# Key and query projections of the two dilated head groups by seven block products in place of eight

**Profile.** One profiled execution on the slowest core, in us unless ns is written; L12 is line 12 of the kernel. 1 busy time (PEld: TensorE's weight loads), 2 busy tenths in 40 slices (PEclk: granted clock), 3 DMA queues, 4 the chain that ended last, 5 costly groups with the idle time before them and its releaser, 6 DMA issues.

```text
span 3002.6 us, 44433 instructions; the slowest of 8 cores (2989.0 to 3002.6 us)
## 1 busy us (share of the span) xinstructions
PE 2945.4 (98%) x18424; PEld 1734.7 (58%) x18424; DVE 1673.6 (56%) x2857; ACT 970.4 (32%) x1874; POOL 198.7 (7%) x377
## 2 busy tenths in 40 slices
PE   7999999999999999999999999999999999999998
PEld 4777755565557448458457444464475485484443
DVE  3544312313486667667566556567576576675545
ACT  3555313314533221221221245414212212212335
POOL 0000000000000000000001010000000000001000
PEclk9999999999999999999999999999999999999999
DMA  9423432222164554554445657784545445546452
GB/s 199 138 102 111 78 64 41 44 52 47 37 179 85 92 91 74 101 85 81 89 85 92 112 100 164 218 193 77 90 74 99 84 84 93 91 79 113 92 98 113
DMA packets 105116, 295.56 MB, mean 98 GB/s; under 512 B 35665, under 2 KB 39505, under 8 KB 98129
## 3 DMA queue, kind: packets, MB, share of 16 engines
q0 software_dynamic: 54224, 196.24, 37.8%
q1 hardware_dynamic: 43010, 85.78, 8.7%
q10 hardware_dynamic: 7680, 10.68, 1.1%
HBM read 461.42 MB, written 27.46 MB: 163 GB/s over the span
## 4 chain that ended last, share of the span: by engine, by line
PE 84%; DMA 5%; DVE 5%; ACT 4%; issue 2%; SPq 0%; POOL 0%; DVEq 0%; ACTq 0%; POOLq 0%
PE bank L1204 33%; PE bank L936 16%; PE bank L917 15%; PE bank L1245 13%; PE bank L974 2%; DMA ring<-wd 1%; DMA ring<-wi 1%; ACT xnb L1479 1%; DVE xnb L2096 1%; DMA xb<-xs 1%; PE bank L1268 1%; PE bank L1097 1%; PE bank L1076 1%; PE bank L1068 1%; DMA h<-xs 1%
## 5 line engine op out<-in xcount | busy, mean ns | idle before, releaser
L917 PE MATMUL bank<-xa,ring 128*128 128x512 bf16 (+1 forms) x2304 | 404.7, 332 | 2.1 <-DMA ring<-wi 2.1
L1204 PE MATMUL bank<-A,ring 128*128 128x512 bf16 x1344 | 317.5, 379 | 0.0
L917 PEld LDWEIGHTS bank<-xa,ring 128*128 128x128 bf16 x2304 | 222.1, 98 | 149.3 <-DMA ring<-wi 2.4
L936 PE MATMUL bank<-ring,hr 128*128 128x512 bf16 x1152 | 265.5, 380 | 0.0
L1204 PE MATMUL bank<-hr,ring 128*128 128x512 bf16 x1008 | 245.0, 379 | 0.0
L1204 PEld LDWEIGHTS bank<-A,ring 128*128 128x128 bf16 x1344 | 131.5, 98 | 158.5
L936 PEld LDWEIGHTS bank<-ring,hr 128*128 128x128 bf16 x1152 | 112.6, 98 | 132.6 <-issue 1.6
L1733 DVE TENSOR_TENSOR h<-bank,h 128x512 f32<-128x512 f32 x224 | 150.1, 686 | 38.5 <-DMA h<-xs 13.8
L936 PE MATMUL bank<-ring,xa 128*128 128x512 bf16 x744 | 167.1, 379 | 1.8 <-DVE xa L1302 1.8
L1204 PEld LDWEIGHTS bank<-hr,ring 128*128 128x128 bf16 x1008 | 98.7, 98 | 118.9
L1204 PE MATMUL bank<-hr,w4q 128*128 128x512 bf16 x672 | 158.8, 379 | 0.0
(11 more groups left out here) (203 smaller groups left out, 4835.4 us busy)
## 6 DMA issues: line engine op xcount, KB each, us to landing
ring<-wg POOLq DMA_DIRECT2D x88, 512.0 KB, 6.8
ring<-wu POOLq DMA_DIRECT2D x88, 512.0 KB, 6.8
ring<-wd POOLq DMA_DIRECT2D x88, 512.0 KB, 7.0
xb<-xs SPq DMA_DIRECT2D x32, 1024.0 KB, 5.0
ring<-wi POOLq DMA_DIRECT2D x40, 512.0 KB, 8.5
ring<-wo POOLq DMA_DIRECT2D x32, 512.0 KB, 10.8
ring<-wl POOLq DMA_DIRECT2D x32, 512.0 KB, 13.2
out<-yb SPq DMA_DIRECT2D x15, 1024.0 KB, 5.1
```

The source lines that it names most:

```text
L917: inst = nc.tensor.matmul(dst, lhs(k), rhs(k), start=(k == 0), stop=(k == KC - 1))
L936: inst = nc.tensor.matmul(dst, lhs(k), slots_n[SLOT[c]][:, kk, :], start=(n == 0 and kk == 0 and not begun), stop=(n == len(cs) - 1 and kk ...
L1204: inst = nc.tensor.matmul(dst, w_[:, kk, :], rhs, start=(m in (4, 3) and kk == 0), stop=(m not in (4, 3) and kk == 7), skip_group_check=True)
```

**Old kernel.**

| what | value |
|---|---|
| time, median of 3 runs | 3004.91 us (3004.4 to 3007.62) |
| time of the profiled execution | 3004.38 us |
| its span, slowest core (3) | 3002.6 us |
| spans of the eight cores | 2989.0 to 3002.6 us |
| TensorE matmul busy | 2945.4 us, 98% |
| VectorE busy | 1673.6 us, 56% |
| ScalarE busy | 970.4 us, 32% |
| granted TensorE clock, mean | 0.997 to 0.999 |

**Task.**

```python
def reference(x, p, rel_bias, norm_mix_g, w_in, ...):
    h = x                                              # (2, 8192, 2048)
    xn = rms_norm(h, norm_mix_g[i])
    proj = xn @ w_in[i]                                # (B,S,5120): pool 512 | q 1536 | k 1536 | v 1536
    y_pool = pool_mixer(u_pool, pool_w[i], pool_scale[i])
    y_attn = dilated_mixture_attention(q, k, v, rel_bias)   # 12 heads of 128, three groups of four heads,
                                                            # (window, dilation) = (128,1), (512,4), (2048,16)
    h = h + jnp.concatenate([y_pool, y_attn], axis=-1) @ w_out[i]
    hn = rms_norm(h, norm_ffn_g[i])
    h = h + (jax.nn.silu(hn @ w_gate[i]) * (hn @ w_up[i])) @ w_down[i]     # D_FF = 5632
    gate = jax.nn.sigmoid(rms_norm(h, norm_ple_g[i]) @ w_ple_gate[i])
    h = h + gate * (p[i] @ w_ple_proj[i])
    return rms_norm(h, final_norm_g)
```

**Modification.** For six of the eight (head, pair of token groups) combinations of each group, the keys and queries of two 512-token groups are computed as one 2 x 2 block matrix product: token groups left and right, channel halves low and high, key and query weights as the two output blocks. It takes seven products of eight matmuls (`KP`) in place of four fills of sixteen. VectorE makes five sums of token blocks (`XS`, two halves each, kept from head to head while the pair stays the same) and five sums of weight blocks for each head (`KW`). ScalarE copies parts out of PSUM, VectorE seeds and joins them. The heads take pairs (0 and 1), (1), (1 and 0), (0); the pair that a head leaves out is computed by fills as before. The sums of tokens and weights lie in ring slots 6 to 11 and in regions free at the time, so that the weights of these two groups go through slots 0 to 5. The items' scores and transposes take banks 4, 5 and 6 (transposes the two halves of bank 6), and banks 0 to 3 go to the products.

```diff
+HEADS = []
+XSUM = {}
+PAIRS = ((0, 1), (1,), (1, 0), (0,))
+PRODUCTS = (4, 3, 2, 1, 5, 7, 6)
+EIGHT = FILL / 2
+
+
+def head_weights(g, j, T):
+
+    for op, lag in enumerate((-1.2, 0.3, 1.0, 2.2, 3.7) if len(PAIRS[j]) > 1 else (-5.0, 0.1, 0.8, 2.2, 3.7)):
+        at(T + lag, "KW", g, j, op)
+
+
+def head_pair(g, j, pair, T):
+
+    before = HEADS[-1] if HEADS else None
+    HEADS.append((g, j, pair))
+    for n, m in enumerate(PRODUCTS):
+        if m in (4, 3, 1, 7, 6) and (g, j, pair, m) not in XSUM:
+            if before[:2] == (g, j):
+                for half in range(2):
+                    at(T - 7 * EIGHT + {4: 5.4, 3: 7.3, 1: 9.2, 7: 12.8, 6: 16.2}[m] + 1.25 * half, "XS", g, j, pair, m, half)
+                XSUM[(g, j, pair, m)] = (g, j, pair, m)
+            else:
+                assert before[2] == pair
+                XSUM[(g, j, pair, m)] = XSUM[before + (m,)]
+    for m in PRODUCTS:
+        T = fill(T, EIGHT, "KP", g, j, pair, m)
+    at(T + 0.9, "KQ", g, j, pair)
+    return T
...
+        for n, m in enumerate((4, 3, 1, 7, 6) if g == 1 else (7, 6)):
+            for half in range(2):
+                at(1.3 * half + (t + 45 + 2.6 * n if g == 1 else t + 17 * FILL + 2.5 + 2.6 * n), "XS", g, 0, 0, m, half)
+            XSUM[(g, 0, 0, m)] = (g, 0, 0, m)
         for idx in range(20 if g == 1 else 17):
             t = fill(t, FILL, "V", g, idx)
         seg.append(((g, -1), start, t))
         for j in range(4):
             start = t
-            for c in range(5):
-                t = fill(t, FILL if c or g == 1 else 1.6, "K", g, j, c)
-            for c in range(1, 5):
-                t = fill(t, FILL, "Q", g, j, c)
+            t = fill(t, FILL if g == 1 else 1.6, "K", g, j, 0)
+            pairs = PAIRS[j]
+            if len(pairs) == 1:
+                for kind in ("K", "Q"):
+                    for c in range(2):
+                        t = fill(t, FILL, kind, g, j, 1 + 2 * (1 - pairs[0]) + c)
+            head_weights(g, j, t)
+            for n, pair in enumerate(pairs):
+                t = head_pair(g, j, pair, t)
...
+    if k == "XS":
+        return [("KX", i) for i in {4: (2, 3), 3: (4, 5)}.get(step[4], ())]
+    if k == "KW":
+        return [("K",) + step[1:3], ("Q",) + step[1:3], ("KX", 1)]
+    if k == "KP":
+        own = {3: ["K"], 5: ["K", "Q"], 4: ["Q"], 2: ["Q"]}.get(step[4], [])
+        return [(x,) + step[1:3] for x in own] + [("KX", i) for i in range(6)]
...
+    if k == "KX":
+        return [6 + c[1]]
+    if k in ("V", "K", "Q") and c[1] < 2:
+        return range(6)
...
-            where = (3 if two else 5, 0, 512)
+            where = (4 if two else 5, 0, 512)
         elif k == "T":
             two = ITEMS[s[1]][0] != 2 and s[1] // 2 % 2
-            where = (4 if two else 6, 0, 256)
+            where = (6, 256, 512) if two else (6, 0, 256)
...
+        XT_ = {m: sb(f"xs{m}", [128, 8, 512], BF16, o)
+               for m, o in ((4, RING + 8 * 4096), (3, RING + 10 * 4096), (1, R + 20 * K1))}
+        XL_ = {(g, m): sb(f"xs{m}_{g}", [128, 8, 512], BF16, o)
+               for g, m, o in ((1, 7, KQ0 + 18432), (1, 6, KQ0 + 26624), (0, 7, R), (0, 6, R + 8 * K1))}
+        kt12, kt21 = (sb(n, [128, 512], F32, RING + 6 * 4096 + o) for n, o in (("kt12", 0), ("kt21", 2048)))
+        KWS = {m: sb(f"kw{m}", [128, 8, 128], BF16, o)
+               for m, o in ((1, RING + 7 * 4096), (6, RING + 7 * 4096 + 2048), (7, R + 64768))}
...
+            def product_head(s):
+
+                _, g, j, pair, m = s
+                q = (g, j, pair)
+                if m in (4, 3):
+                    have(("Q" if m == 4 else "K", g, j))
+                    free(s)
+                elif m == 2:
+                    pe.wait_ge(kq_parted, (q, "s4"))
+                    pe.wait_ge(kw_summed, (g, j, 1))
+                elif m == 1:
+                    pe.wait_ge(kq_seeded, q)
+                    pe.wait_ge(kw_summed, (g, j, 2))
+                elif m == 5:
+                    pe.wait_ge(kw_summed, (g, j, 4))
+                elif m == 7:
+                    pe.wait_ge(kq_parted, (q, "D"))
+                    pe.wait_ge(kw_summed, (g, j, 3))
+                else:
+                    pe.wait_ge(kq_parted, (q, "D"))
+                    pe.wait_ge(kw_summed, (g, j, 0))
+                if m not in (2, 5):
+                    pe.wait_ge(x_summed, XSUM[(g, j, pair, m)] + (1,))
+                lhs = KWS[m] if m in KWS else wpart(g, j, *{2: (1, 0), 3: (0, 0), 4: (1, 1), 5: (0, 1)}[m])
+                rhs = xpart(0, 0, pair) if m == 2 else xpart(1, 1, pair) if m == 5 else xsum(g, m)
+                for k in range(8):
+                    inst = nc.tensor.matmul(psum(s), lhs[:, k, :], rhs[:, k, :], start=(m in (3, 4) and k == 0),
+                                            stop=(m not in (3, 4) and k == 7), skip_group_check=True)
+                inst.then_inc(filled.sem, filled.tick(s))
...
+        def part_head(q, m):
+
+            g, j, pair = q
+            n = HEADS.index(q)
+            src = psum(("KP",) + q + (6 if m == "end" else m,))
+            if m in (4, 2, 1, 5):
+                act.wait_ge(filled, ("KP",) + q + (m,))
+            if m == 4:
+                if n == 0:
+                    act.wait_ge(filled, ORDER[LASTUSE[SLOT_BEFORE[("KX", 0)]]])
+                else:
+                    act.wait_ge(kq_parted, (HEADS[n - 1], "q22"))
+                nc.scalar.copy(kt21[:], src).then_inc(kq_parted.sem, kq_parted.tick((q, "s4")))
+            elif m == 2:
+                act.wait_ge(kq_seeded, q)
+                nc.scalar.copy(kt21[:], src).then_inc(kq_parted.sem, kq_parted.tick((q, "c21")))
+                wait_kq(act, g, j)
+                dst, src = by_block(QT[j % 2], g, 0, 2 * pair + 1, src)
+                nc.scalar.activation(dst, src, AF.Copy, scale=-QSCALE).then_inc(kq_parted.sem, kq_parted.tick((q, "q21")))
+            elif m == 1:
+                free(("KD",) + q, act)
+                nc.scalar.copy(psum(("KD",) + q), src).then_inc(kq_parted.sem, kq_parted.tick((q, "D")))
+            elif m == 5:
+                if n > 0:
+                    act.wait_ge(kq_joined, (HEADS[n - 1], 11))
+                nc.scalar.copy(kt12[:], src).then_inc(kq_parted.sem, kq_parted.tick((q, "c12")))
+            elif m == "end":
+                act.wait_ge(kq_joined, (q, 22))
+                dst, src = by_block(QT[j % 2], g, 0, 2 * pair + 2, kt21[:])
+                nc.scalar.activation(dst, src, AF.Copy, scale=-QSCALE).then_inc(kq_parted.sem, kq_parted.tick((q, "q22")))
...
+        def join_head(q, m):
+
+            g, j, pair = q
+            src = psum(("KP",) + q + (m,))
+            if m in (3, 5, 7, 6):
+                dve.wait_ge(filled, ("KP",) + q + (m,))
+            if m in (5, 7):
+                wait_kq(dve, g, j)
+            if m == 3:
+                free(("KA",) + q, dve)
+                dve.wait_ge(kq_parted, (q, "s4"))
+                nc.vector.tensor_tensor(out=psum(("KA",) + q), in0=src, in1=kt21[:], op=ALU.add
+                                        ).then_inc(kq_seeded.sem, kq_seeded.tick(q))
+            elif m == 5:
+                dve.wait_ge(kq_parted, (q, "c12"))
+                dst, src = by_block(KT[j % 2], g, 1, 2 * pair + 2, kt12[:])
+                nc.vector.tensor_copy(dst, src).then_inc(kq_joined.sem, kq_joined.tick((q, 12)))
+            elif m == 7:
+                dve.wait_ge(kq_parted, (q, "c12"))
+                dst, src = by_block(KT[j % 2], g, 1, 2 * pair + 1, src)
+                less = by_block(KT[j % 2], g, 1, 2 * pair + 1, kt12[:])[1]
+                nc.vector.tensor_tensor(out=dst, in0=src, in1=less, op=ALU.subtract
+                                        ).then_inc(kq_joined.sem, kq_joined.tick((q, 11)))
+            elif m == 6:
+                dve.wait_ge(kq_parted, (q, "c21"))
+                nc.vector.tensor_tensor(out=kt21[:], in0=src, in1=kt21[:], op=ALU.subtract
+                                        ).then_inc(kq_joined.sem, kq_joined.tick((q, 22)))
+
+        def head_token_sum(g, j, pair, m, half):
+
+            if HEADS.index((g, j, pair)) > 0 and (g, j, pair) != (0, 0, 0):
+                dve.wait_ge(filled, ("KP",) + HEADS[HEADS.index((g, j, pair)) - 1] + (m,))
+            elif g == 0:
+                dve.wait_ge(filled, ("PV", even(LAST_ITEM[(1, 3)] - 2)))
+            else:
+                for z in range(28, 32):
+                    for hf in range(2):
+                        dve.wait_ge(copied(("TR", z, hf)), ("TR", z, hf))
+                if m in (4, 3):
+                    for i in ((2, 3) if m == 4 else (4, 5)):
+                        dve.wait_ge(filled, ORDER[LASTUSE[SLOT_BEFORE[("KX", i)]]])
+                elif m == 1:
+                    dve.wait_ge(normed, 31)
+                else:
+                    dve.wait_ge(filled, ("PV", N2 - 2))
```

(90 more changed lines are left out.)

**Effect.** About level: a run takes 0.17% less time than it did.

The changed kernel takes 2999.95 us (median of 21 runs) beside 3004.66 us for the kernel before in the same comparison. The ratio is 0.9983, 95% interval 0.9975 to 0.9991: 5 us faster (2.7 to 7.5), a quarter of the 20.8 us that the removed matmuls are worth. Executions in which the cores of a die ran at a lower clock (8 of the changed kernel's 21) are left out of the ratio, not out of the medians.

What follows compares the result with a forecast made beforehand. TensorE's column count was taken to set the time in the heads: 20.8 us of matmuls removed less about 12 us of stall gave 9 us net, leaned to 12: 2993 us, 8 in 10 between 2984 and 3004.

Steps and rivals of the forecast that it cites:

- the case given 76%: Whole kernel: faster by over 0.2%, chance 0.76; beside it, within 0.2% had 0.16 and slower 0.08.
- The removed matmuls: Heads of both groups: seven products of eight matmuls replace four fills of sixteen; twelve of sixteen pairs change, 20.8 us off TensorE's path.
- Stalls from bunched sums on VectorE: Heads: ten sums (12.2 us) planned into 12 us where a head passes between pairs; TensorE stall about 12 us in all.
- its terms, 7, 2 and 3.6: TensorE stall in us: 7 for two third heads, 2 for two first heads, 3.6 for late seeds or copies in twelve pairs.
- the third heads, 3.5 us each: Third head of each group: sums, attention items and joins make 19 us of VectorE work in 12; 3.5 us TensorE stall each.
- The two first heads, 1 us each: First head of each group, where ten sums fall at the change of pair: 1 us of TensorE stall each.
- The 0.3 us put down for each of twelve pairs: Each of the twelve changed pairs: TensorE stalls 0.3 us for a seed or copy that arrives late, 3.6 us in all.
- leaned 3 us above its own sum: Whole kernel: net gain of 9 us raised to 12 us because slack may hide part of the stall.
- The rival told beside it: Heads: VectorE's in-order sums delay every pair 2 us, third heads 4 us more each; 32 us stall, 3016 us; slower had 0.08.

**Why the prediction held in time, and where its sum was wrong.**

The kernel became faster by 5 us (ratio 0.9983, 0.9975 to 0.9991), where 12 were forecast. 2999.95 us lies inside the range of 2984 to 3004; the direction was right, but the case given 76%, faster by over 0.2%, was not what came. The main cause of the small gain was not in the forecast at all: a burst of weight loads right behind the heads took back 8.6 us. Two steps of the sum were wrong, in opposite directions: the stall in the heads was put too high, and the stretch behind them at nothing.

**The removed matmuls: right.** Eight matmuls of 512 columns fewer for each of twelve pairs, at 0.216 us each, were put at 20.8 us off TensorE's path. Three of the four heads in which one of the two pairs of token groups changed gave the full 1.73: from 35.7 to 34.0 us, from 34.1 to 32.4 and from 34.8 to 33.1. With the token sums at the pair changes cut short as well, all eight heads together took 253.1 us, against 273.05 - 20.8 = 252.3 if nothing stalled.

**Stalls from bunched sums on VectorE: right mechanism, more than twice too large.** It was said that ten block sums of tokens would crowd each change of pair inside a head, together with the joins of the products and softmax steps. They do: VectorE is busy 29 to 30 us of 34 in the third heads, a join that could run at 710.7 us starts at 713.6, and the TensorE product behind it waits 1.16 us. The price was put at about 12 us in all (its terms, 7, 2 and 3.6, add up to 12.6). The heads lost 5.0 (257.3 - 252.3), and 4.2 of these went away when the forty sums were cut from 2048 to 16 elements. The mis-sized term is the third heads, 3.5 us each: both together lost about 2.7. The likely reason, which no run tested, is that each sum has some 5 us before its product needs it, so that most of VectorE's excess fits into that. The two first heads, 1 us each, were near: 1.9 together. The 0.3 us put down for each of twelve pairs was also too much: with the sums cut short, 0.8 us is left in all.

**The missing step, and the main cause of the small gain: a burst of weight loads behind the heads.** The sum ended with the last head. The stretch after it, the pool projection, went from 86.3 to 94.9 us with unchanged matmuls and took back 8.6 of the heads' 15.8 us. The change keeps its block sums in half of the weight ring until the last product and squeezes the heads' weights into the other half, so seven output-projection loads of 512 KB, which used to go out one by one over 100 us, go out within 7.7 us. For 20 us the DMA engines are full, and the small stores of the attention records (33 KB each) take 11.4 us to land in place of 1.6. The softmax writes into the buffer that those stores empty: VectorE waits 19.5 us for them, TensorE waits for the last head's attention items, and the granted clock falls: the window in which TensorE is busy only 3.27 us of 5 is followed by windows at 0.76 and 0.90 of full (all on core 0).

This is shown from both sides. With six of the seven loads spread over the pool projection, the changed kernel took 2988.82 us (ratio to the kernel before 0.9952, 0.9938 to 0.9966), the pool projection 87.2 us, and the wait for the stores fell to 0.9 us on core 0 (at most 1.4 on any). With the loads of the unchanged kernel held back into the same burst and nothing else done, the pool projection took 95.0 us and the kernel 3013.67 (ratio 1.0036, 1.0024 to 1.0049). The new PSUM places of scores and transposes, alone in the old kernel, changed no head by more than 0.01 us and the pool projection by 0.1.

The stores and the weight loads are issued by different engines. The Trainium skill, "DMA: Bandwidth & Descriptors", section "Queues, rings and completion order", says that each DMA engine takes turns between its queue rows packet by packet, and that an issuing engine's queue row runs on the same DMA engines as the others. The trace agrees as far as the sharing goes: the stores' queue has no load in it, yet their landing grew from 1.6 to 11.4 us. Which packets they waited behind stays open.

**The two errors together.** 12 us of stall were forecast and about 13.6 came (5.0 in the heads, 8.6 behind them), so the forecast's total was near while its account was not: the two errors nearly cancelled, which is luck. Adding the 0.7 us in the values of group 0 gives 20.8 - 5.0 - 8.6 - 0.7 = 6.5 us, less than a microsecond from the 7.2 us of the two profiled executions and inside the interval of the timed ones (2.7 to 7.5 us). The forecast had also leaned 3 us above its own sum (12 for 9) for slack that might hide stalls; no run gives a reason for that. The rival told beside it, 2 us of wait in every pair, would have cost 24 us in the heads; they lost 5.0. Of the 0.7 us in the values of group 0, 0.54 is a wait that the kernel before did not have: on all eight cores the first halo fill of group 0 waits for ScalarE's copy of the last value fill.

**What to carry to other kernels.**

When a change takes buffers that prefetches pass through, ask when each later load will now be issued, not only whether it comes in time: here TensorE waited for no weight in the pool and output projections, and the loads still cost 8.6 us by filling the DMA engines that small, urgent stores share. Pacing them against the matmuls of the next stage gave 9 us back. A bunch of work on an in-order engine cost far less here (1.1 to 1.6 us a head) than its excess over the interval (7 us): weigh each piece against the time to its reader before putting a price on it.

**What else the runs showed.**

A scatter of 128x512 f32 out of SBUF (`kt`) took ScalarE 1.111 us, while the same scatter out of PSUM took 0.603. On VectorE a copy out of SBUF in that scattered order took 0.608 us. Its subtraction that reads both inputs in scattered order and writes bf16 took 1.034 us, the one in plain order that writes f32 0.685 (L1773, L1762, L1896, L1901 and L1905 of the changed kernel). The forecast had put joins at 0.70 and copies at 0.59 us.

The burst also cost clock. Behind TensorE's first idle window in the pool projection, core 0's granted clock was at the lower of its two levels (half, 1.2 GHz) for 3.4 us from 772.6 us on; the windows of 5 us at 0.76 and 0.90 (from 770 and 775 us) each hold a part of that stretch. Each of the eight cores had 3.4 to 6.8 us of it. The unchanged kernel had 3.4 to 6.8 us too once its loads were held back into the burst, and none there without it; the changed kernel had none once its loads were spread. By an estimate from these stretches, half speed over 3.4 to 6.8 us takes at most 1.7 to 3.4 us, so most of the 8.6 us is waiting.
